# Roots of the norms taken by ScalarE inside the PSUM bank, reciprocals written back there, products read from it

**Trace summary.** The page is one execution under the profiler, slowest core; times in us unless marked ns, Lnnn a source line. Parts: engine busy times, 40 slices in busy tenths (PEclk is TensorE's granted clock), DMA queues, the critical chain, the costliest instruction groups (busy, mean ns, idle before and its releaser), DMA issues.

```text
span 1922.2 us, 26266 instructions
## 1 busy us (share of the span) xinstructions
PE 1793.4 (93%) x9882; PEld 1538.3 (80%) x9882; DVE 1459.0 (76%) x1379; ACT 1150.6 (60%) x1000; POOL 392.9 (20%) x170
## 2 busy tenths in 40 slices
PE   7778999999896698899999999999999999999997
PEld 7767798999896688788787887887878878788785
DVE  6987364561488837788888888888888888888886
ACT  5224534443332352667777777777777777777775
POOL 2433414778144350010010000100101001010010
PEclk8988999999998898899999999999999999999998
DMA  6422344555442233899999999999999999999994
GB/s 212 149 85 88 117 147 128 163 170 181 148 146 88 88 128 138 329 364 370 353 378 342 364 381 351 376 351 369 379 346 369 363 356 378 351 364 369 367 376 176
DMA packets 144253, 514.12 MB, mean 267 GB/s; under 512 B 8208, under 2 KB 81984, under 8 KB 95424
## 3 DMA queue, kind: packets, MB, share of 16 engines
q1 hardware_dynamic: 140208, 498.80, 70.1%
q0 software_dynamic: 3984, 14.45, 2.7%
HBM read 505.34 MB, written 7.88 MB: 267 GB/s over the span
## 4 chain that ended last, share of the span: by engine, by line
PE 75%; DVE 14%; ACT 6%; issue 4%; POOL 1%; DMA 0%; ACTq 0%; DVEq 0%; POOLq 0%
PE bank L1046 51%; PE bank L799 15%; DVE cy L1415 4%; PE bank L1000 3%; PE bank L1091 1%; DVE qkT L1461 1%; ACT w_hi L1299 1%; DVE w_lo L1351 1%; ACT w_hi L1145 1%; DVE rstd L1459 1%; DVE w_lo L1675 1%; DVE gates L1557 1%; PE bank L909 1%; ACT L1307 1%; ACT L1299 1%
## 5 line engine op out<-in xcount | busy, mean ns | idle before, releaser
L1675 DVE TENSOR_TENSOR w_lo<-raw,w_hi 128x2048 fp32r<-128x2048 f32 x381 | 870.1, 2291 | 148.5 <-ACT w_hi L1299 146.8
L1299 ACT ACTIVATE w_hi<-raw 128x2048 fp32r<-128x2048 f32 x378 | 725.0, 1921 | 228.5 <-PE bank L1046 228.4
L1046 PE MATMUL bank<-w_hi,xg_hi 128*128 128x512 f32 x1008 | 405.7, 402 | 8.6 <-DVE w_lo L1675 7.4
L1046 PE MATMUL bank<-w_hi,xg_lo 128*128 128x512 f32 x1008 | 399.5, 396 | 0.0
L799 PE MATMUL bank<-hn_hi,w_hi 128*128 128x272 f32 (+1 forms) x1152 | 347.6, 302 | 34.8 <-DVE gates L1487 12.4
L799 PE MATMUL bank<-hn_lo,w_hi 128*128 128x272 f32 (+1 forms) x1152 | 337.7, 293 | 0.0
L799 PE MATMUL bank<-hn_hi,w_lo 128*128 128x272 f32 (+1 forms) x1152 | 337.6, 293 | 0.0
L692 POOL TENSOR_TENSOR w_lo<-raw,w_hi 128x2048 fp32r<-128x2048 f32 (+1 forms) x61 | 276.9, 4553 | 265.7 <-ACT w_hi L1145 265.7
L1046 PE MATMUL bank<-w_lo,xg_hi 128*128 128x512 f32 x1008 | 277.1, 397 | 0.0
L799 PEld LDWEIGHTS bank<-hn_hi,w_hi 128*128 128x128 f32 x1152 | 224.3, 195 | 43.6 <-issue 21.3
L765 POOL TENSOR_TENSOR held<-spare 128x1 f32<-128x1 f32 x18 | 26.9, 1495 | 1052.0 <-ACT ytok L1321 538.5
(11 more groups left out here) (268 smaller groups left out, 1866.7 us busy)
## 6 DMA issues: line engine op xcount, KB each, us to landing
raw<-in_w_e SPq DMA_DIRECT2D x381, 1024.0 KB, 7.0
raw<-in_w_in SPq DMA_DIRECT2D x42, 1024.0 KB, 5.1
raw<-in_w_ff_gate SPq DMA_DIRECT2D x11, 1024.0 KB, 5.3
raw<-in_w_ff_up SPq DMA_DIRECT2D x11, 1024.0 KB, 5.3
raw<-in_w_ff_down SPq DMA_DIRECT2D x10, 1024.0 KB, 4.9
raw<-in_w_out SPq DMA_DIRECT2D x8, 1024.0 KB, 4.8
raw<-in_w_attn_o SPq DMA_DIRECT2D x4, 1024.0 KB, 5.0
fbm<-f_rows POOLq DMA_DIRECT2D x2, 1088.0 KB, 6.7
```

The costliest lines, as they stand in the source:

```text
L1046: mm = nc.tensor.matmul(bank[:, :], lhs, w[:, k, c:c + BANK], start=(first and n == 0), stop=(last and n == total - 1))
L1299: a_(w_hi[:, b % SPLIT, :], raw[:, b % RAW, :], ACT.Copy).then_inc(hi_ready, 1)
L1675: v.tensor_tensor(w_lo[:, b % SPLIT, :], raw[:, b % RAW, :], w_hi[:, b % SPLIT, :].bitcast(F32), ALU.subtract).then_inc(lo_ready, 1)
```

**Starting point.**

| what | value |
|---|---|
| time, median of three | 1924.73 us |
| profiled execution, its own time | 1924.11 us |
| its span in the trace | 1922.2 us |
| TensorE busy | 1793.4 us (93%) |
| VectorE busy | 1459.0 us (76%) |
| ScalarE busy | 1150.6 us (60%) |
| GpSimd busy | 392.9 us (20%) |
| chain that ended last, by engine | TensorE 75%, VectorE 14%, ScalarE 6%, issue 4% |
| gate stage with its norms, layer 0 (104 to 168 us) | TensorE busy 50.98 us, VectorE 52.87 us of 64.00 |
| scaling of a q or k sum of squares into SBUF (line 1454) | 16 times, median 0.43 us |
| reciprocal of 128 x 272 (line 1459) | 16 times, median 1.85 us |
| product of a q or k tile (line 1461) | 16 times, shortest 0.50, median 3.35, longest 4.86 us |

**Computes.**

```python
def rms_norm(x, g, eps=1e-6):
    xf = x.astype(jnp.float32)
    y = xf * lax.rsqrt(jnp.mean(xf * xf, axis=-1, keepdims=True) + eps)
    return (y * g.astype(jnp.float32)).astype(x.dtype)

def layer_norm(x, g, b, eps=1e-5):
    ...
    y = (xf - mu) * lax.rsqrt(var + eps)
...
    q = rms_norm(q.reshape(B, L, ATT_HEADS, HEAD_DIM), q_norm).transpose(0, 2, 1, 3)
    k = rms_norm(k.reshape(B, L, ATT_HEADS, HEAD_DIM), k_norm).transpose(0, 2, 1, 3)
...
    u = jax.nn.silu(layer_norm(u, conv_ln_g, conv_ln_b))
...
        hn = rms_norm(h, norm_mix[l])
...
        hn = rms_norm(h, norm_ffn[l])
```

**Patch.** ScalarE takes each root straight from the PSUM bank and writes it back there, with the mean's factor as its scale and epsilon as its bias (from a new small tile). VectorE writes the reciprocal into the same bank and the product reads it from there; the bank is given back by that product. The two q and k tiles that were multiplied within the attention are multiplied in the gate stage, before the first scores are taken. A root of one column is taken ahead of the squares of each of the three norms of the residual stream; for the first of them ScalarE waits until epsilon is set.

```diff
@@ -183,7 +183,6 @@
 
     QK = [i + b for i in range(QT) for b in (0, QT)]
     QK_AFTER = [QK[0:1], QK[1:2], QK[2:3], [], QK[3:4], QK[4:5], QK[5:6], QK[6:8]]
-    QK_LATE = 2
     assert 2 * QT == 8 == GATES_H == len(QK_AFTER)
     for l in range(DEPTH):
         order += [("norm", l)]
@@ -264,6 +263,8 @@
         ftok = sb("ftok", [P, 3 * HEADS])
         frow = sb("frow", [HEADS, L])
         qgain = sb("qgain", [P, 2])
+        eps = sb("eps", [P, 2])
+        root_warm = sb("root_warm", [P, 1])
         nmax = sb("nmax", [P, 2, 3])
         rsum = sb("rsum", [P, 2, 3])
         rinv = sb("rinv", [P, 2, 3])
@@ -345,7 +346,6 @@
         ppad = at("mixers", "ppad", [P, PT_, PAD_P + L])
         ptm = at("mixers", "ptm", [META, L])
         rms = at("mixers", "rms", [P, 2, L])
-        rstd = at("mixers", "rstd", [P, 2, L])
         silu = at("mixers", "silu", [P, 2, L])
         iota_i = rms[:, 1, 0:SLOTS].bitcast(I32)
 
@@ -409,7 +409,6 @@
         pool_mix = sem("pool_mix")
         qk_sq = sem("qk_sq")
         qk_root = sem("qk_root")
-        qk_ready = sem("qk_ready")
         fg_log = sem("forget_log")
         ls_ready = sem("log_sigmoid_ready")
         s_frow = sem("decay_rows_stored")
@@ -823,7 +822,7 @@
                 norm_sum(("norm", l), 2 * l)
                 if l == 0:
                     pe.wait_ge(consts, 12)
-                    pe.wait_ge(zeroed, BANKS + 3)
+                    pe.wait_ge(zeroed, BANKS + 5)
                     pe.wait_ge(s_rest, 16)
 
                 def normed(kt):
@@ -902,7 +901,7 @@
                 def scores(h):
                     b, i = HD * (h % 2), h // 2
                     bank = free_unit(pe, ("s", l, h))
-                    pe.wait_ge(qk_ready, l * 2 * QT + 2 * (h // 2 + 1))
+                    wait_taken(pe, ("qk_ms", l, QK[2 * (h // 2) + 1]))
                     for j in score_tiles(l):
                         a, n = TOK[j]
                         c0, keys = S_COL[j]
@@ -1146,18 +1145,26 @@
 
             split = Splitter(high_part)
 
+            NORMS = (("norm", 0), ("norm", "ffn"), ("norm", 1))
+
             def high_normed(n):
                 for kt in range(KD):
-                    act_e.wait_ge(hn_raw, n * KD + kt + 1)
+                    if kt < KD - 1:
+                        act_e.wait_ge(hn_raw, n * (KD - 1) + kt + 1)
+                    else:
+                        wait_taken(act_e, NORMS[n])
                     a_(hn_hi[:, kt, :], hn[:, kt, :], ACT.Copy).then_inc(hn_high, 1)
 
             def root(n):
 
-                split.before((("norm", 0), ("norm", "ffn"), ("norm", 1))[n])
-                wait_taken(act_e, (("norm", 0), ("norm", "ffn"), ("norm", 1))[n])
-                a_(rms[:, 0, :], rms[:, 0, :], ACT.Sqrt).then_inc(root_ready, 1)
+                split.before(NORMS[n])
+                bank = ready_unit(act_e, NORMS[n])
+                a_(bank[:, 0:L], bank[:, 0:L], ACT.Sqrt, bias=eps[:, 0:1], scale=1.0 / D).then_inc(root_ready, 1)
 
             def squares(n):
+                if n == 0:
+                    act_e.wait_ge(zeroed, BANKS + 5)
+                a_(root_warm[:, :], eps[:, 0:1], ACT.Sqrt)
                 for kt in range(KD):
                     if n == 0:
                         act_e.wait_ge(s_x[kt // (KD // X_PARTS)], 16)
@@ -1195,10 +1202,13 @@
                 def layer_normed():
 
                     split.before(("var", l))
-                    wait_taken(act_e, ("var", l))
-                    a_(rms[:, 1, :], rms[:, 1, :], ACT.Sqrt).then_inc(ln_root, 1)
+                    bank = ready_unit(act_e, ("var", l))
+                    a_(bank[:, 0:L], bank[:, 0:L], ACT.Sqrt, bias=eps[:, 1:2]).then_inc(ln_root, 1)
                     for c in range(CT):
-                        act_e.wait_ge(ln_scaled, l * CT + c + 1)
+                        if c < CT - 1:
+                            act_e.wait_ge(ln_scaled, l * (CT - 1) + c + 1)
+                        else:
+                            wait_taken(act_e, ("var", l))
                         for dst in (conv_hi, csq):
                             a_(dst[:, c, :], cy[:, c, :], ACT.Silu, bias=pcol(l, C_LB + c)).then_inc(conv_act, 1)
 
@@ -1206,8 +1216,8 @@
                     if n == sum(len(QK_AFTER[g]) for g in range(GATES_LN + 1)):
                         layer_normed()
                     split.before(("qk_ms", l, i))
-                    wait_taken(act_e, ("qk_ms", l, i))
-                    a_(silu[:, n % 2, :], rms[:, n % 2, :], ACT.Sqrt).then_inc(qk_root, 1)
+                    bank = ready_unit(act_e, ("qk_ms", l, i))
+                    a_(bank[:, 0:L], bank[:, 0:L], ACT.Sqrt, bias=eps[:, 0:1], scale=1.0 / HD).then_inc(qk_root, 1)
 
                 def high_values(h):
 
@@ -1336,6 +1346,8 @@
             for i in range(BANKS):
                 v.memset(psum[i][:, :], 0.0).then_inc(zeroed, 1)
             v.memset(fg[:, :], 0.0).then_inc(zeroed, 1)
+            v.memset(eps[:, 0:1], EPS_RMS).then_inc(zeroed, 1)
+            v.memset(eps[:, 1:2], EPS_LN).then_inc(zeroed, 1)
 
             steps.did(v.memset(head_ones[:, :], 0.0))
             steps.settle()
@@ -1355,10 +1367,9 @@
 
             def norm(name, n, l, gain):
 
-                bank = ready_unit(dve, name)
-                frees(name, v.tensor_scalar(rms[:, 0, :], bank[:, 0:L], 1.0 / D, EPS_RMS, ALU.mult, ALU.add))
+                bank = psum[unit[name] % BANKS]
                 dve.wait_ge(root_ready, n + 1)
-                steps.did(v.reciprocal(rstd[:, 0, :], rms[:, 0, :]))
+                steps.did(v.reciprocal(bank[:, 0:L], bank[:, 0:L]))
                 steps.settle()
                 if n == 0:
                     dve.wait_ge(s_par, 16)
@@ -1366,8 +1377,11 @@
                     if n == 0 and kt == 2:
                         low.first()
                     if kt < KD:
-                        v.scalar_tensor_tensor(hn[:, kt, :], hT[:, kt, :], pcol(l, gain + kt), rstd[:, 0, :], ALU.mult, ALU.mult)\
-                         .then_inc(hn_raw, 1)
+                        ins = v.scalar_tensor_tensor(hn[:, kt, :], hT[:, kt, :], pcol(l, gain + kt), bank[:, 0:L], ALU.mult, ALU.mult)
+                        if kt < KD - 1:
+                            ins.then_inc(hn_raw, 1)
+                        else:
+                            frees(name, ins)
                     if kt > 0:
                         dve.wait_ge(hn_high, n * KD + kt)
                         v.tensor_tensor(hn_lo[:, kt - 1, :], hn[:, kt - 1, :], hn_hi[:, kt - 1, :].bitcast(F32), ALU.subtract)\
@@ -1448,28 +1462,29 @@
                     taps((2 * QT + i) * per, per)
                 steps.did(v.tensor_scalar(qgain[:, 0:1], pcol(l, C_QN), float(HD) ** -0.5, None, ALU.mult))
                 steps.did(v.tensor_copy(qgain[:, 1:2], pcol(l, C_KN)))
-
-                def mean_square(n):
-                    bank = ready_unit(dve, ("qk_ms", l, QK[n]))
-                    frees(("qk_ms", l, QK[n]), v.tensor_scalar(rms[:, n % 2, :], bank[:, 0:L], 1.0 / HD, EPS_RMS, ALU.mult, ALU.add))
+                steps.settle()
 
                 def norm_qk(n):
                     i = QK[n]
                     dve.wait_ge(qk_root, l * 2 * QT + n + 1)
-                    steps.did(v.reciprocal(rstd[:, n % 2, :], silu[:, n % 2, :]))
+                    bank = psum[unit["qk_ms", l, i] % BANKS]
+                    steps.did(v.reciprocal(bank[:, 0:L], bank[:, 0:L]))
                     steps.settle()
-                    v.scalar_tensor_tensor(qkT[:, i, :], qkT[:, i, :], qgain[:, i // QT:i // QT + 1], rstd[:, n % 2, :],
-                                           ALU.mult, ALU.mult).then_inc(qk_ready, 1)
+                    frees(("qk_ms", l, i), v.scalar_tensor_tensor(qkT[:, i, :], qkT[:, i, :], qgain[:, i // QT:i // QT + 1], bank[:, 0:L],
+                                                                  ALU.mult, ALU.mult))
 
                 def layer_norm():
 
-                    bank = ready_unit(dve, ("var", l))
-                    frees(("var", l), v.tensor_scalar(rms[:, 1, :], bank[:, 0:L], EPS_LN, None, ALU.add))
+                    bank = psum[unit["var", l] % BANKS]
                     dve.wait_ge(ln_root, l + 1)
-                    steps.did(v.reciprocal(rstd[:, 1, :], rms[:, 1, :]))
+                    steps.did(v.reciprocal(bank[:, 0:L], bank[:, 0:L]))
                     steps.settle()
                     for c in range(CT):
-                        v.scalar_tensor_tensor(cy[:, c, :], cy[:, c, :], pcol(l, C_LG + c), rstd[:, 1, :], ALU.mult, ALU.mult).then_inc(ln_scaled, 1)
+                        ins = v.scalar_tensor_tensor(cy[:, c, :], cy[:, c, :], pcol(l, C_LG + c), bank[:, 0:L], ALU.mult, ALU.mult)
+                        if c < CT - 1:
+                            ins.then_inc(ln_scaled, 1)
+                        else:
+                            frees(("var", l), ins)
                     for c in range(PT_):
                         bank = ready_unit(dve, ("mix", l, c))
```

(6 more changed lines are left out.)

**Outcome.** New time over old: 0.982, so faster.

The changed kernel took 1889.32 us (median of four runs, 1887.46 to 1890.69), the kernel before 1924.36 us (median of four, 1922.55 to 1925.85); the ratio is 0.982, with a 95% interval of 0.9808 to 0.9833. That is 35 us off, where 21.7 us off had been forecast.

A forecast was written before the change was run, and what follows sets the result against it. TensorE waits for VectorE in the gate stages, then sets the pace itself. Gate stages 26.4 - 8 = 18.4 us, residual norms some 1.5, clock 1 to 2: about 21.5 us off, so 1903 us, range 1895 to 1913.

The forecast's parts named there:

- The main cause: Gate stages: q or k product, 4.86 us beside GpSimd's subtraction, 0.50 undisturbed; freeing it saves VectorE about 15 us in layer 0.
- the product from the bank would not be held: q and k norms: a product reading the bank escapes GpSimd's hold, as PSUM evictions do; about 15 us freed in layer 0.
- the size of the sum: Whole kernel: gate stages 18.4 us, norms some 1.5, clock 1 to 2; about 21.5 us gained.
- The remaining wait for the first probabilities: Gate stages: TensorE's wait of 6.4 and 7.5 us stays in part, put at 4 us a layer.
- The term for the clock: TensorE: a higher granted clock after shorter waits may add 1 to 2 us of gain.
- the wait for gate tiles would vanish: Gate stages: TensorE's waits for a gate tile to leave its bank, 6.2 and 6.3 us, should go.
- The loss from the two norms moved ahead of the first scores: Gate stage, on VectorE: two reciprocals and products ahead of the first scores, 2 x (1.85 + 0.50) = 4.7 us.
- The gain from the scalings left out and the waits for the root behind them: Layer 0's gate stage, VectorE: eight scalings of 0.43 us and most 0.50 us root waits go, some 7 us.
- The three residual norms: Residual stream: each loses a 0.4 us scaling, the third also a 1.28 us table load; net gain some 1.5 us.
- the first norm of the kernel: First residual norm: loses about 0.8 us, as its squares now wait for epsilon.

**Why the prediction was right in direction and too small.**

**The main cause was named rightly.** The time fell from 1924.4 to 1889.3 us above all because the product of a q or k tile, which had its two tensor inputs in SBUF, no longer waits for GpSimd's subtraction of a weight block. The sixteen products took 45.4 us before and 8.0 after. With only the reciprocal of these norms put back into SBUF the changed kernel took 1910.9 us; with GpSimd's subtractions of gate blocks 3 to 7 cut to 64 of 2048 columns in addition, 1890.2; and the kernel before with its subtractions cut in that way, 1893.8. The traces show the same in single instructions: products of 4.6 to 4.9 us with both inputs in SBUF where they start at most 0.31 us after a subtraction, and 0.50 us with one in PSUM. The one of 4.86 us ended at 135.49 us, 0.30 us after its subtraction (135.19).

The forecast that the product from the bank would not be held rested on the evictions from PSUM not being held, and the trace of before shows that. Here is one that adds a bank to a tile in SBUF, and GpSimd's subtraction around it:

```profile
284.47 0.44 DVE L1582 TENSOR_TENSOR hT<-bank,hT 128x272 f32<-128x272 f32 x1 [2.56 <-PE bank L799]
...
284.25 4.59 POOL L692 TENSOR_TENSOR w_lo<-raw,w_hi 128x2048 fp32r<-128x2048 f32 x1 [1.39 <-ACT w_hi L1145]
```

All sixteen of this line take 0.42 to 0.44 us, inside a subtraction or not. A gate tile (line 1487) is taken out of its bank in 0.50 us at 181.91 us, inside a subtraction from 179.78 to 184.37, and in 0.50 us at 109.93 with none; the 48 take 0.46 to 0.50.

**The step that failed is the size of the sum.** I forecast 21.5 us, and the profiled executions are 36.6 us apart. The forecast left TensorE too long a wait for the first probabilities, allowed too little for its clock, and had no term for the experts.

**The remaining wait for the first probabilities was sized too large.** I had put it at 4 us a layer, and it measured 1.7. The order forecast came true (two reciprocals and two products, then scores and softmax behind the last gate tile), but TensorE has two more gate tiles and the scores to do meanwhile, 8.5 us from the first scores at 136.6 us to where it begins to wait at 145.1. The estimate carried a margin over this that no row supported. This makes 4.6 us of the miss. I had also left out a wait of 1.5 us in the whole span for the line that makes the q and k sums of squares (888 before), which went too.

**The term for the clock was too small.** I had allowed 1 to 2 us. In the two gate stages alone TensorE's busy time fell by 3.9 us, and outside the experts by 6.6 us in all, while its mean granted clock rose from 0.964 to 0.972. The matmuls right behind the first turning of probabilities in layer 0 show it, before and then after (start, duration in us):

```profile
163.01 0.43 PE L799 MATMUL bank<-hn_hi,w_hi 128*128 128x272 f32 x1
163.24 0.43 PE L799 MATMUL bank<-hn_lo,w_hi 128*128 128x272 f32 x1
```

```profile
148.03 0.29 PE L798 MATMUL bank<-hn_hi,w_hi 128*128 128x272 f32 x1
148.15 0.29 PE L798 MATMUL bank<-hn_lo,w_hi 128*128 128x272 f32 x1
```

Behind the wait of 6.4 us of before they start 0.23 us apart, at a granted clock of 0.50 (162.5 to 164.1 us), and from 164.3 us on 0.12 us apart, at 1.00; behind the wait of 1.7 us of the changed kernel they start 0.12 us apart at once, at 1.00 (147.7 to 149.5 us). So the shorter wait gave the difference in its length and some of the slow matmuls behind it: the gate stage of layer 0 lost 11.3 us of idle time and also 3.0 us of busy time, at a granted clock of 1.00 instead of 0.87. The kernel before with only GpSimd's subtractions cut shows the same: counted from the first gate tile, TensorE is busy 75.7 us in its two gate stages, against 79.9 in the kernel before and 75.8 in the changed one. A shorter wait didn't always bring this. Behind all eight waits for the first probabilities of 5.15 to 12.68 us in the seven kernels the first matmuls started 0.21 to 0.23 us apart, but so they did behind two of the six of 1.15 to 1.87 us: one of 1.87 us in layer 1 with only GpSimd's subtractions cut, and one of 1.73 us in layer 0 with the product's operand in SBUF as well. No run changed the clock alone, so not all of the 6.6 us need be its own.

**The experts were not in the sum at all.** They took 1123.6 us instead of 1127.6 with the same matmuls, at a granted clock of 1.00 in both. The changed kernel with the reciprocal in SBUF has this too (1124.0), and the kernel before with the subtractions cut has not (1127.6). So 4.0 us of the 36.6 are neither the product's nor the clock's gain, and their cause stays open.

**The step that the wait for gate tiles would vanish** came true, 12.4 us in two layers before and none after, but its reason is only half shown. I had put the wait down to VectorE, held up by the products. In the changed kernel with the reciprocal back in SBUF, where products of up to 4.6 us are back, this wait stayed away; TensorE waited only 2.2 us at gate tiles, for banks that a product gave back.

**The loss from the two norms moved ahead of the first scores** was put at 4.7 us a layer. The two reciprocals and products take 4.7 us in the changed kernel (138.12 to 142.83 us). With this move alone the kernel before, where each norm also waits for its root, took 1934.1 us against 1923.4, or 5.3 more a layer.

**The gain from the scalings left out and the waits for the root behind them** was counted as freed VectorE time, some 7 us a layer, and capped by TensorE. VectorE reached the first scores 13.7 us earlier in layer 0 (142.75 instead of 156.44), where over 15 had been forecast. With the q and k scalings put back into the changed kernel it took 1896.7 us, so they are worth 7.4 us in two layers.

**The three residual norms** were put at a net gain of 1.5 us, and the traces show 1.6. From the first matmul of the sum of squares to the first of the following projection the feed-forward norm went from 8.3 to 7.8 us and the one of layer 1 from 10.4 to 9.0, where the table load left the path. For the first norm of the kernel a loss of 0.8 us had been forecast, as its squares wait for epsilon. The squares' first matmul starts 1.2 us later (5.36 before, 6.54 after), but the first projection only 0.2 us (18.65 and 18.87), less than it varies among the kernels of the experiments (18.2 to 19.3). The root and table load of layer 1's norm, in the timeline of ScalarE, of before and then of after:

```profile
503.56 1.28 ACT L1158 ACT_TABLE_LOAD   x1
504.85 0.43 ACT L1158 ACTIVATE rms<-rms 128x272 f32<-128x272 f32 x1
```

```profile
489.14 1.89 ACT L1144 ACTIVATE w_hi<-raw 128x2048 fp32r<-128x2048 f32 x1
490.94 0.44 ACT L1162 ACTIVATE bank<-bank,eps 128x272 f32<-128x272 f32 x1
```

After the change the root follows the copy of a weight block directly, with no load between. Before, the load took 1.28 us and the root started 0.01 us after its end (504.84 and 504.85 us), so 1.28 us is all that the load took there.

In short, of the 35 us about 21.6 hang on where the product's operand lies, 7.4 on the shorter chain of the q and k norms and 1.6 on the residual norms; 4.0 lie in the experts without a known cause, and the two norms moved ahead cost some of the gain. The first two are differences to the changed kernel with one part taken back, so the parts need not add up to the whole. The range ended at 1895 us because the remaining wait and the clock were put near their lowest on the side of the gain, and because nothing allowed for a gain outside the stages that the change touches.

**What to carry to other kernels.**

Look for instructions of one group with very different durations (0.50 to 4.86 us here), and ask what ran on the neighbouring engine when the long ones ended; such a group may pay far more for where its operand lies than for its work. If one of two inputs can stay in PSUM, leave it there while GpSimd subtracts (0.50 us for the product here, against 4.58 with the reciprocal in SBUF), but count how long the bank is held and what the fixed order of banks then forces forward. When you sum removed waits of TensorE, look at the matmuls behind them as well, in rows at either clock (0.23 us apart here at a granted clock of 0.50, 0.12 at 1.00), and give what they may add a range: here they came slow even behind one wait of 1.73 us. And compare the untouched stages too, cut at the same instruction in both kernels: a difference there belongs to no term of yours.

**What the runs showed that I had not expected.**

- The reciprocal wasn't held by GpSimd, neither from SBUF (1.85 us from 116.03, beside a subtraction from 115.75 to 120.37, in the kernel before) nor in its bank (1.85 us from 128.00 in the changed kernel, inside the stretch of subtractions from 126.44 to 135.60). Of a norm's instructions only the product with two tensor inputs in SBUF was.
- Reading and writing the bank cost VectorE next to nothing: the reciprocal took 1.86 us in the bank (median of sixteen in the changed kernel) against 1.85 in SBUF, the product 498 ns against 502.
- Where the product's operand went back to SBUF, the delay no longer showed as a wait for VectorE to take a gate tile. The largest part, 11.0 us, showed at the first turning of probabilities (14.5 us in the two layers against 3.5).
- The experts, which the change doesn't touch, ran 4.0 us shorter in the changed kernel.
